# Stick-breaking attention: from a scan along the keys of each query row to keys on partitions, segments of eight keys and one scan of segment totals

## The edit

A step is now two blocks of 128 queries (of one segment index s), one pair of heads and 1024 keys: 144 steps. Scores are computed with keys on partitions, so that partition p of tile j holds key 8p + j. The sigmoid writes eight fp16 tiles of 512 columns (slots 1 to 8 of F; two heads by 256 queries). Inside the segments of eight keys the running products are made by seven whole-tile fp16 products (`loc` before the scan, `e` after). Only slot 8, the segment totals, is transposed (`tt`), scanned once along 4 rows of 130 columns with 0/1 data in D1 or C1 as the additive operand (`scan`), transposed back (`xt`) and copied to slot 0 (`xc`). GpSimd carries the last column to the next step (`tot`). Value products take 256 columns each. The keys' and values' orders, the masks (a product of MKA and MKB), the difference of values (on VectorE in place, `fv`, with `xf` and `xfix` at the edges), and the inputs' layout in memory (xkp, xtp, xqp, xh) follow. The projections of four halves (1024 tokens) precede the first step instead of two; all pooling (`u`, `mixd`, `yp`) moves to the last segment, with its weights loaded then. The normalisation runs for each pair of heads (32 times) instead of each block (16 times). In the token stage the buffers and the loads of its weights are placed anew; w_out loads as bf16 without a scale, the gain being multiplied into y. W_gate and W_ple load after the last step.

```diff
-UNITS = [(m, pr, c) for m in range(15, -1, -1) for pr in range(4) for c in range(16 - m)]
+STEPS = [(s, pr, t) for s in range(7, -1, -1) for pr in range(4) for t in range(8 - s)]
...
 def on_vector(n):
-    return n % 2 == 1 if n < 8 else n < 36
+    return n % 2 == 1 and n < 40
...
+    for kk in range(-3, NS + 1):
+        if step(kk - 1):
+            plan.items.append(("val", kk - 1, 2))
...
+        if step(kk):
+            s, pr, t = STEPS[kk]
+            plan.items.append(("scan", kk))
+            if not is_last(kk):
+                plan.items.append(("tot", kk))
...
+        if step(kk + 2):
+            plan.items.append(("sig", kk + 2, 0))
+        score(4 * kk + 9)
+        if step(kk):
+            plan.items.append(("xt", kk))
         plan.flush()
...
+        phases.gap(kk, 0)
+        if step(kk):
+            plan.items.append(("xc", kk))
+        score(4 * kk + 10)
+        if step(kk):
+            plan.items.append(("val", kk, 0))
+        if step(kk + 2):
+            plan.items.append(("sig", kk + 2, 1))
+        if step(kk + 1):
+            plan.items += [("loc", kk + 1, i) for i in range(4)] + [("tt", kk + 1)]
+        plan.flush()
+        phases.gap(kk, 1)
+        score(4 * kk + 11)
+        if step(kk + 2):
+            plan.items.append(("sig", kk + 2, 2))
+        if step(kk):
+            plan.items += [("e", kk, 0), ("e", kk, 1)]
+            if is_last(kk):
+                plan.items.append(("end", kk))
+            plan.items.append(("val", kk, 1))
+        plan.flush()
+        phases.gap(kk, 2)
+        score(4 * kk + 12)
+        if step(kk + 2):
+            plan.items.append(("sig", kk + 2, 3))
+        if step(kk):
+            plan.items.append(("e", kk, 2))
+        plan.flush()
+        phases.gap(kk, 3)
...
                 elif kind == "score":
...
+                    e.wait_ge(s_f, n - 1)
+                    if t == 0:
+                        for hh in range(2):
+                            e0.matmul(z[:, hh * 512:(hh + 1) * 512].rearrange("p (j b t) -> p j b t", j=2, b=2),
+                                      lhsT=MKA[0:32, :], rhs=MKB[0:32, :, :, (3 - a) * 32:(3 - a) * 32 + 128],
+                                      start=True, stop=False)
+                    for par in range(2):
+                        for hh in range(2):
+                            lo, hi = hh * 64, hh * 64 + 64
+                            at = (s + t) * 1024 + (2 * a + par) * 128
+                            inst = e0.matmul(z[:, hh * 512 + par * 256:hh * 512 + (par + 1) * 256],
+                                             lhsT=KTP[pr][lo:hi, at:at + 128], rhs=QT2[s % 2][lo:hi, pr, :],
+                                             start=(t > 0), stop=(t > 0 or par == 1))
+                    inst.then_inc(s_z, 1)
+                elif kind == "tt":
...
+                    e.wait_ge(s_loc, 4 * k + 4)
+                    e.wait_ge(s_xc, k)
+                    for r in range(4):
+                        inst = e0.transpose(TTR[:, r, 2:130], F[k % 3][:, 8, r * 128:(r + 1) * 128], ident16)
+                    inst.then_inc(s_tt, 1)
+                elif kind == "xt":
+                    k = item[1]
+                    e.wait_ge(s_scan, k + 1)
+                    for r in range(4):
+                        inst = e0.transpose(TTR[:, r, 2:130], S[:, 130 * r + 1:130 * r + 129], ident16)
+                    inst.then_inc(s_xt, 1)
+                elif kind == "val":
...
+                        tiles = [(0, 7)]
...
+                        tiles = [(2, 1), (4, 3), (6, 5)]
...
+                        tiles = [(1, 0), (3, 2), (5, 4), (7, 6)]
+                    for slot, j in tiles:
                         for hh in range(2):
...
+                            lo, hi = hh * 64, hh * 64 + 64
+                            at = (8 * (s + t) + j) * 128
+                            inst = e0.matmul(OB[lo:hi, :], lhsT=FVP[pr][:, at + lo:at + hi],
+                                             rhs=F[k % 3][:, slot, hh * 256:(hh + 1) * 256],
+                                             start=(t == 0 and part == 0), stop=(is_last(k) and slot == 7))
...
                 elif kind == "sig":
+                    _, k, a = item
+                    n = 4 * k + a
+                    e.wait_ge(s_z, n + 1)
+                    e.wait_ge(s_val, 3 * (k - 2))
+                    e0.activation(out=F[k % 3][:, 1 + 2 * a:3 + 2 * a, :].rearrange("p j (h t) -> p j h t", h=2),
+                                  in_=Z[n % 2][:, :].rearrange("p (h j t) -> p j h t", h=2, j=2),
+                                  func=AF.Sigmoid, scale=-0.125).then_inc(s_f, 1)
+                elif kind == "xc":
...
+                    e.wait_ge(s_xt, k + 1)
+                    e.wait_ge(s_val, 3 * (k - 2))
+                    e0.activation(out=F[k % 3][:, 0, :].rearrange("p (r t) -> p r t", r=4), in_=TTR[:, :, 2:130],
+                                  func=AF.Copy).then_inc(s_xc, 1)
...
+                elif kind == "loc":
...
+                    if part == 0:
+                        e.wait_ge(s_f, 4 * k + 2)
+                        e0.tensor_tensor(out=f[:, 2:5:2, :], in0=f[:, 2:5:2, :], in1=f[:, 1:4:2, :],
+                                         op=ALU.mult).then_inc(s_loc, 1)
+                    elif part == 1:
+                        e.wait_ge(s_f, 4 * k + 4)
+                        e0.tensor_tensor(out=f[:, 6:9:2, :], in0=f[:, 6:9:2, :], in1=f[:, 5:8:2, :],
+                                         op=ALU.mult).then_inc(s_loc, 1)
+                    elif part == 2:
+                        e.wait_ge(s_loc, 4 * k + 2)
+                        e0.tensor_tensor(out=f[:, 4:9:4, :], in0=f[:, 4:9:4, :], in1=f[:, 2:7:4, :],
+                                         op=ALU.mult).then_inc(s_loc, 1)
+                    else:
+                        e.wait_ge(s_loc, 4 * k + 3)
+                        e0.tensor_tensor(out=f[:, 8, :], in0=f[:, 8, :], in1=f[:, 4, :],
+                                         op=ALU.mult).then_inc(s_loc, 1)
                 elif kind == "scan":
...
+                    e.wait_ge(s_tt, k + 1)
+                    e.wait_ge(s_xt, k)
+                    if t > 0:
+                        e.wait_ge(s_tot, totals_before(k))
+                    e0.tensor_tensor_scan(out=S, data0=TT[:, 0:520], data1=(C1 if t == 0 else D1), initial=0.0,
+                                          op0=ALU.mult, op1=ALU.add).then_inc(s_scan, 1)
+                elif kind == "e":
...
+                    if part == 0:
+                        e.wait_ge(s_xc, k + 1)
+                        e.wait_ge(s_loc, 4 * k + 4)
+                        e0.tensor_tensor(out=f[:, 2:5:2, :], in0=f[:, 2:5:2, :],
+                                         in1=f[:, 0:1, :].to_broadcast([128, 2, 512]), op=ALU.mult).then_inc(s_e, 1)
+                    elif part == 1:
+                        e.wait_ge(s_e, 3 * k + 1)
+                        e0.tensor_tensor(out=f[:, 6, :], in0=f[:, 6, :], in1=f[:, 4, :], op=ALU.mult).then_inc(s_e, 1)
+                    else:
+                        e.wait_ge(s_e, 3 * k + 2)
+                        e0.tensor_tensor(out=f[:, 1:8:2, :], in0=f[:, 1:8:2, :], in1=f[:, 0:7:2, :],
+                                         op=ALU.mult).then_inc(s_e, 1)
```

More of the change, by code:

```diff
@@ L32, in wait_ge, with first_step, sequence, is_last @@
             self.passed[sem.num] = val
-F16 = mybir.dt.float16
-UNITS = [(m, pr, c) for m in range(15, -1, -1) for pr in range(4) for c in range(16 - m)]
[L38 to L45, removed]
+STEPS = [(s, pr, t) for s in range(7, -1, -1) for pr in range(4) for t in range(8 - s)]
+NS = len(STEPS)
+def first_step(s):
+    return sum(4 * (8 - k) for k in range(s + 1, 8))
+def sequence(k):
+    s, pr, t = STEPS[k]
+    return 4 * (7 - s) + pr
+def is_last(k):
+    s, pr, t = STEPS[k]
+    return t == 7 - s
+def last_step(q):
+    return max(k for k in range(NS) if sequence(k) == q)
+def totals_before(k):
+    return sum(1 for i in range(k) if not is_last(i))
+def ends_before(k):
+    return sum(1 for i in range(k) if is_last(i))
 def pooled(m):
@@ L72, in block_fills, with projections @@
[L72 to L80, removed]
+def projections(s):
+    out = []
+    for i in range(4):
+        h = 4 * (7 - s) + i
+        v = [[(("v_mm", h, par, part), 0.45) for part in range(4)] for par in range(2)]
+        k = [[(("k_mm", h, g, part), 0.45) for part in range(4)] for g in range(2)]
+        q = [(("q", h // 2, part), 0.6) for part in range(4)]
+        if i % 2 == 0:
+            out += [v[0], v[1], [(("rbc", h // 2), 1.2)], k[0], k[1]]
+        elif h == 1:
+            out += [v[0], v[1], q, k[0], k[1]]
+        else:
+            out += [q, v[0], v[1], k[0], k[1]]
+    return out + [[(("v0", s), 0.3)], [(("vrow", s) if s < 7 else ("vlast", s), 0.25)], [(("xf", s), 0.45)]]
@@ L83, in outs, with phase_fills @@
+def phase_fills(s):
+    if s > 0:
+        return projections(s - 1)
```

(156 more changed lines are left out.)

865 lines of the change are left out of this document (436 added, 429 removed).

## What the kernel has to compute

```python
z = jnp.einsum('bqhd,bkhd->bhqk', qb, kb) * dh ** -0.5
mask = s_idx[None, :] < t_idx[:, None]
log_fail = jnp.where(mask, jax.nn.log_sigmoid(-z), 0.0)
after = lax.cumsum(log_fail, axis=3, reverse=True) - log_fail
log_a = jax.nn.log_sigmoid(z) + after
a = jnp.where(mask, jnp.exp(log_a), 0.0)
out = jnp.einsum('bhqk,bkhd->bqhd', a, vb)
```

## The kernel as it stood

| what | value |
|---|---|
| median of 2 runs | 2020.72 us (2019.94 to 2021.51) |
| the profiled execution | 2025.41 us, span 2023.5 us, granted clock 0.967 |
| PE busy | 1729.8 us, 16649 instructions |
| DVE busy | 1422.6 us, 2112 |
| ACT busy | 1216.3 us, 1761 |
| POOL busy | 236.1 us, 384 |
| PE, transposes to PX (L957) | 346.8 us, 2176 |
| PE, value products (L974) | 233.6 us, 4352 |
| PE, scores (L942) | 215.7 us, 1088 |
| 600 to 900 us: PE, DVE, ACT busy | 269.11, 270.44, 251.77 us of 300 |
| last sigmoid of the attention | between 1320 and 1340 us |
| first sigmoid of the attention | shortly after 90 us |

### Its profile

One profiled execution on the slowest core, in us unless ns is written; L12 is line 12 of the kernel. 1 busy time (PEld: TensorE's weight loads), 2 busy tenths in 40 slices (PEclk: granted clock), 3 DMA queues, 4 the chain that ended last, 5 costly groups with the idle time before them and its releaser, 6 DMA issues.

```text
span 2023.5 us, 47700 instructions; the slowest of 8 cores (2000.4 to 2023.5 us)
## 1 busy us (share of the span) xinstructions
PE 1729.8 (85%) x16649; PEld 1087.0 (54%) x16799; DVE 1422.6 (70%) x2112; ACT 1216.3 (60%) x1761; POOL 236.1 (12%) x384
## 2 busy tenths in 40 slices
PE   2799987998789998989888887756999999999996
PEld 0465554555455555544545454434666666666663
DVE  1478997989789888989999999952343344344433
ACT  2356776788688878888888888842233233323232
POOL 1121120121020202010000000001000010101100
PEclk9899998999999999999999999977999999999998
DMA  9843334553342515123101014352131222222221
GB/s 214 191 108 59 76 78 79 81 90 76 52 81 43 99 30 91 35 61 54 39 12 15 4 28 148 135 193 68 49 96 60 71 97 70 71 82 84 66 70 42
DMA packets 112964, 156.70 MB, mean 77 GB/s; under 512 B 18568, under 2 KB 88712, under 8 KB 110688
## 3 DMA queue, kind: packets, MB, share of 16 engines
q1 hardware_dynamic: 62304, 113.34, 17.4%
q0 software_dynamic: 50432, 40.33, 15.6%
HBM read 181.38 MB, written 29.36 MB: 104 GB/s over the span
## 4 chain that ended last, share of the span: by engine, by line
PE 51%; DVE 22%; issue 14%; ACT 6%; DMA 3%; POOL 2%; SPq 1%; DVEq 1%; ACTq 0%; POOLq 0%
DVE HB L1291 15%; PE BG L1006 9%; PE Z L1020 8%; PE PX L957 6%; PE BG L846 4%; PE PX L974 4%; PE Z L942 3%; PE PX L1044 3%; PE BG L815 3%; PE PX L784 3%; DVE HB L1297 3%; PE BG L876 2%; DVE HB L1310 2%; ACT HB L1195 2%; DMA BIG<-xk 2%
## 5 line engine op out<-in xcount | busy, mean ns | idle before, releaser
L1291 DVE TENSOR_TENSOR_SCAN HB<-FB,HB 128x257 f16<-128x257 f32 x960 | 669.9, 743 | 54.2 <-ACT FB L1162 32.5
L1162 ACT ACTIVATE FB<-Z 128x1024 f32<-128x1024 f32 x544 | 560.4, 1030 | 116.6 <-DVE HB L1297 93.5
L957 PE MATMUL PX<-IDF,HB 128*128 128x128 f32 x2176 | 346.8, 283 | 106.7 <-DVE HB L1297 69.6
L1297 DVE TENSOR_TENSOR HB<-HB,FB 128x512 f16<-128x512 f16 x544 | 395.2, 727 | 0.0
L1169 ACT ACTIVATE ATS<-PX 128x512 f32<-128x512 f32 x544 | 327.6, 602 | 90.4 <-PE PX L957 82.2
L957 PEld LDWEIGHTS PX<-IDF,HB 128*128 128x128 f32 x2176 | 247.5, 144 | 226.5 <-issue 209.2
L1216 ACT ACTIVATE ATS<-BG 128x512 f32<-128x512 f32 x128 | 76.5, 597 | 334.5 <-PE BG L1006 334.5
L974 PE MATMUL PX<-ATS,BIG 128*64 128x128 f16 x4352 | 233.6, 229 | 9.2 <-issue 6.6
L942 PE MATMUL Z<-BIG,QTB 64*128 64x512 bf16 x1088 | 215.7, 393 | 0.8 <-DVE QTB L1270 0.8
L974 PEld LDWEIGHTS PX<-ATS,BIG 128*64 128x64 f16 x4352 | 142.7, 110 | 104.1 <-issue 104.1
L1347 DVE TENSOR_TENSOR UT<-ATS 128x512 bf16<-128x512 f32 x64 | 44.3, 692 | 218.0 <-ACT ATS L1216 218.0
(11 more groups left out here) (113 smaller groups left out, 1683.8 us busy)
## 6 DMA issues: line engine op xcount, KB each, us to landing
BIG<-xk SPq DMA_DIRECT2D x64, 512.0 KB, 4.3
FB<-g_post SPq DMA_DIRECT2D x48, 512.0 KB, 4.5
XT<-xt POOLq DMA_DIRECT2D x32, 512.0 KB, 6.8
wuscr<-w_up POOLq DMA_DIRECT2D x32, 256.0 KB, 15.7
wdscr<-w_down POOLq DMA_DIRECT2D x32, 256.0 KB, 9.1
BIG<-wuscr SPq DMA_DIRECT2D x2, 4096.0 KB, 13.4
BIG<-wdscr SPq DMA_DIRECT2D x2, 4096.0 KB, 13.8
XT<-xk SPq DMA_DIRECT2D x11, 512.0 KB, 3.5
```

Source lines behind the costliest of these rows:

```text
L957: inst = e0.transpose(GT[:, (hh * 2 + j) * 128:(hh * 2 + j + 1) * 128], hw[k % 3][:, hh, 1 + 128 * j:129 + 128 * j], IDF[:, :])
L1162: e0.activation(out=fb[k % 3][:, :, 2:514], in_=Z[k % 2][:, :].rearrange("p (h t) -> p h t", h=2), func=AF.Sigmoid, scale=-0.125).then_inc ...
L1291: e0.tensor_tensor_scan(out=h[:, hh, 0:514:2], data0=f[:, hh, 0:514:2], data1=f[:, hh, 1:514:2], initial=init, op0=ALU.mult, op1=ALU.mult) ...
L1297: e0.tensor_tensor(out=h[:, :, 3:514:2], in0=h[:, :, 0:512:2], in1=f[:, :, 2:514:2], op=ALU.mult).then_inc(s_ge, 1)
```

## Forecast, written ahead of the run

The prediction took VectorE in the attention to bound the kernel. It summed 115 + 1075 (attention at 92% utilisation) + 680 us to about 1870, less a little for pooling fills leaving VectorE: 1860 us, between 1770 and 1970.

## On the chip

The kernel needs nearly the same time, 0.43% less.

The changed kernel takes 2015.41 us (median of 25 runs) against 2021.69 for the kernel before (24 runs): ratio 0.9957, with an interval of 0.9939 to 0.9975. It is 0.4% faster where 8% was forecast.

A forecast was written before the change was run, and what follows sets the result against it.

The forecast's parts named there:

- its utilisation: Attention: VectorE would stay at the same 92% utilisation after the change, so the attention lasts about 1075 us.
- 990 us were forecast: VectorE's work in the attention: 6.0 us a step against 8.9, or 865 us, plus about 125 for squares and evictions.
- 1075 were forecast: Length of the attention: VectorE's work at 92% utilisation, about 1075 us.
- The milder rival of the forecast: Attention loop: three in-order engines taking turns could hold a step at 8 us, 1980 us in all; no chance of its own.
- the forecast's 115 and 680 us: Terms of the sum around the attention's 1075 us; the 680 us run from the last sigmoid to the end, left unchanged.
- under 6 us a step: TensorE in the attention: fp16 transposes replace fp32 ones (347 us), so it stays under 6 us a step.
- not 35: TensorE in the first two segments: a whole segment's projections, 35 us, fall on 4 and 8 steps.
- 20 were allowed: First two segments: TensorE is the limit there through the projections, about 20 us more.
- 25 were forecast: Start: first projections cover 1024 tokens instead of 512 ahead of the first score, 25 us more.
- about 90 us: Old kernel: VectorE in the attention bounds it from about 90 to 1343 us.

## Afterwards

### Why the prediction was wrong

The forecast was 1860 us (1770 to 1970); the kernel took 2015, 0.4% under the kernel before.

**The main cause is the order of the instructions on engines that work in order, and the step of the forecast that failed is its utilisation.** The forecast put the attention at VectorE's work divided by 92%, which it took for the old kernel's figure (its trace gives 90%: 1153 of 1278 us between the first and the last sigmoid). VectorE's work was sized well, even too high: 990 us were forecast, and it was busy 924, 229 less than before. But it was busy 76% of that stretch, not 92%: it idled 294 us against 125 in the old kernel, and the stretch took 1218 us where 1075 were forecast. About 178 us of waiting (53 before) were at side work, that is evictions and value differences of the projections and the normalised output, whose inputs TensorE or ScalarE had not made yet, while VectorE's own products of the next step could lie ready behind them in its queue. The longest step, of 18.4 us, shows it: VectorE works 8.3 us of it (TensorE 15.0 us, at a granted clock of 0.72). TensorE waits 2.1 us for the last of four products that could have begun 3.9 us earlier (the scan before them ended at 223.9 us, the first of them began at 227.8). The next scan starts 9.8 us after its transposes were done, 5.8 us of it behind two pieces of side work. With the same instructions in another order, the side work later and the copy of the scanned totals first, the kernel took 1916 us (ratio 0.946, 0.940 to 0.952, to the kernel before), 5.0% less than the changed kernel, the waits at side work fell to 81 us and the attention by 96 us. Moving the copy alone gave 0.9 of these 5.0%. The order is so shown to hold 5.0% of the kernel's time; the last 56 us to the forecast stay open, as no run took them back.

The Trainium skill, page "TensorE: Matmul & The Clock Gate", section "Architectural detail: the array is 16× 32×32, not 1× 128×128", calls the queues of ScalarE and VectorE strict FIFO. The trace agrees: after a scan that ended at 223.9 us, VectorE stood for 3.3 us at a difference of values, and four products with no tie to it waited behind.

**The work of neither VectorE nor TensorE held the step by itself, while the forecast assumed that VectorE's did.** With 126 us less VectorE work (a product cut to an eighth of its columns) the kernel gained 36 to 39 us, and VectorE's waits grew instead. With half of the projections' matmuls left out it gained 1.2%. With that and the clock kept up by added matmuls it gained 1.4%, and with all three edits 2.3%, about 46 us. For the kernel before, half of the projections' matmuls were worth 1.4%. No run cut the work of ScalarE, which was busy 782 of the 1218 us.

**The milder rival of the forecast came nearest.** It put three in-order engines taking turns at 8 us a step and 1980 us. Steps were 8.4 us apart on average. The loop that it named (transposes, scan, transposes, copy) was only a part: VectorE waited 55 us for that copy. Its time is also nearer than its own terms give: 144 steps of 8 us with the forecast's 115 and 680 us around them are 1947 us.

**TensorE was under-sized.** The forecast had it "under 6 us a step"; it was busy 1004 us in 144 steps, 7.0 us, a part of that through its lower clock. The forecast names no masks, which as matmuls of 512 columns took 87 us, and a segment's fills took 44 to 59 us of TensorE in the second to the seventh segment, not 35. So the extra of the early segments was too small: the means from scan to scan were 13.2, 11.7, 10.4 and 9.0 us in the first four segments and 7.9, 7.9, 7.2 and 7.5 in the others. Against 7.5 us a step the first four hold about 115 us more, where 20 were allowed, and these 20 were left out of the forecast's sum of 115, 1075 and 680. In the other order the third to the sixth segment came down to 9.7, 7.2, 6.8 and 7.0, but the first two stayed at 12.1 and 11.6. With half of the projections' matmuls left out, in the old order, the first two took 12.2 and 10.9, only about 10 us less in all, as the clock fell there too (from 0.90 to 0.83 and from 0.93 to 0.86). So neither edit alone frees them; both together were not run, and what bounds them stays open.

**The clock followed the waiting, and raising it by added work gained nothing.** TensorE's granted clock in the attention fell from 0.97 to 0.90, from about 75 to about 250 us at 1.2 GHz. That looked like the answer, as the steps that lay wholly at 2.4 GHz took only 6.8 to 7.5 us in the later segments. Added matmuls raised it to 0.94 and 0.97, and the kernel became 1.0% and 3.4% slower. Half the projections lowered it to 0.79, and the same with matmuls added had 0.94, at the same time (1989 and 1987 us). With less work the clock took back most of what the smaller work gives: with 1001 matmuls fewer TensorE was busy only 36 us less. The steps at full clock may well be just those in which TensorE didn't wait, so their length is no forecast for the others. What the clock costs by itself is not shown, as each added matmul also stood ahead of a wait. In the other order, with the same matmuls, the clock rose to 0.94 and TensorE was busy 957 us instead of 1004: by these figures up to 47 of the 96 us may have come by way of the clock, which is an estimate. The Trainium skill, page "TensorE: Matmul & The Clock Gate", section "What's actually happening", says: "the default state is throttled, and activity releases the throttle". The runs agree in both directions: 0.97 with 15 matmuls added to a step, 0.79 with half of the projections' matmuls left out.

**Ends.** The attention starts 37 us later (62 to 99 us to the first sigmoid), since 1024 tokens are projected first instead of 512; 25 were forecast. The forecast began from about 90 us, which is no first sigmoid of the old trace, so its 115 us were still 16 too many. From the last sigmoid to the end it takes 693 us, 10 more than before; 680 were forecast.

### What to carry to other kernels

A pipeline whose busiest engine was made faster need not keep its utilisation: side work that the slow engine used to hide can now stand ahead of ready loop work in in-order queues. For the engine that was made faster, list what it waits for (the waits by line) and whether ready work lies behind. Put evictions of side work behind the loop work that is ready, just ahead of the moment when their bank is needed. When leaving out work on each of two engines gives only 1 to 2% each, suspect the order, and test it by moving instructions without changing them.

### What the runs showed of the hardware

Less work on TensorE lowered its clock: about 1,000 fewer matmuls left its busy time at 969 us instead of 1004, at a granted clock of 0.79 instead of 0.90, and the kernel gained 1.2%. In the changed kernel no wait of a TensorE instruction for another engine that the profile shows was longer than 2.6 us, and still a fifth of the attention ran at 1.2 GHz. A stretch of it (stretch, length, PE busy and count, clock, DMA share, GB/s):

```profile
716.00:724.00 8.00, 5.84 (x75) 1.00 0.19 65
724.00:732.00 8.00, 7.28 (x49) 0.59 0.50 108
732.00:740.00 8.00, 8.00 (x36) 0.50 0.33 91
740.00:748.00 8.00, 6.29 (x46) 0.71 0.00 1
```

Ahead of the fall TensorE was busy 5.8 of 8 us with 75 matmuls; at 1.2 GHz it is busy all the time with 36.
